# Weight chunks split, waited for and released by halves of their columns, with a third buffer for raw chunks

## The diff under test

The splits of a chunk are done in two halves of 128 columns on both engines, and each half counts up `chunk_ready`. Where a product is formed by halves of the columns (all but v, pw and wo), TensorE waits for the half that it is about to use and counts up `half_done` (for pin, `item_done`) after the first; the split of the first half of chunk n then waits only for the first half of the product of chunk n - 2. A third `stage` buffer is added; the load of chunk n waits for the split of chunk n - 3, and the third load is issued in the first part, behind two waits of its own. To make room, `two_rows` lives for a shorter time, `inv_count` becomes two buffers with two loads, and `merged` is placed before `rows`. The diff, cut to the parts that the program's order depends on:

```diff
--- before.py
+++ after.py
@@ -50,7 +50,8 @@
           + [("bgg", j) for j in range(4)] + [("wpp", j) for j in range(4)] + [("wpg", j) for j in range(4)]
           + [("wo", j) for j in range(4)])
 CHUNK_AT = {c: n for n, c in enumerate(CHUNKS)}
-STAGES = 2
+STAGES = 3
+HALF = CHUNK // 2
 
 
 RING = 4
@@ -72,6 +73,16 @@
 def taken_out(n):
 
     return sum(eng == ITEMS[n][2] for _, _, eng in ITEMS[:n + 1])
+
+
+def by_halves(n):
+
+    return CHUNKS[n][0] not in ("v", "pw", "wo")
+
+
+def halves_counted(n):
+
+    return sum(by_halves(i) and CHUNKS[i][0] != "pin" for i in range(n + 1))
 
 
 def last_item(n):
@@ -202,6 +212,7 @@
     KW = 4
     kw_place = [place(f"kw_{n}{s}", [P, DK], START, TAIL, F32R) for s in range(KW) for n in ("hi", "lo")]
     kw_hi, kw_lo = [a for a, _ in kw_place[0::2]], [a for a, _ in kw_place[1::2]]
+    two_rows = buf("two_rows", [P, P], START, TAIL, F32R)
     k_shift = buf("k_shift", [P, DK], START, TAIL, F32R)
     m_part = [buf(f"m_part{s}", [P, DK], START, TAIL) for s in range(2)]
 
@@ -225,9 +236,10 @@
 
 
     part = 4 * KT * CHUNK
-    stage = [buf(f"stage{s}", [P, KT, CHUNK], KEYS, OUT, at=wk_at + part * s) for s in range(STAGES)]
+    stage = [buf(f"stage{s}", [P, KT, CHUNK], KEYS, OUT, at=wk_at + part * s) for s in range(2)]
     w_hi = [buf(f"w_hi{s}", [P, KT, CHUNK], KEYS, OUT, F32R, at=at) for s, at in enumerate((wk_at + 2 * part, h_place[0][1]))]
     w_lo = [buf(f"w_lo{s}", [P, KT, CHUNK], KEYS, OUT, F32R, at=at) for s, at in enumerate((wk_at + 3 * part, h_place[2][1]))]
+    stage.append(buf("stage2", [P, KT, CHUNK], KEYS, OUT, at=la_place[0][1] + 1120))
     lr_own = buf("lr_own", [P, OWN], KEYS, KEYS, F32R, at=wlr_at)
     shift_part = [buf(f"shift_part{s}", [P, DK], KEYS, QUERIES) for s in range(2)]
     z_own = [buf(f"z_own{d}", [P, HEADS, OWN + 1], KEYS, STATES) for d in range(2)]
@@ -316,7 +328,7 @@
         "m_done", "m_fwd_added", "m_part_ready", "m_bwd_added"))
     stage_done = {s: sem(f"stage_done{s}") for s in range(TAIL, Y_GLA)}
     chunk_loaded = [sem(f"chunk_loaded{s}") for s in range(STAGES)]
-    chunk_hi, chunk_ready = sem("chunk_hi"), sem("chunk_ready")
+    chunk_hi, chunk_ready, half_done = sem("chunk_hi"), sem("chunk_ready"), sem("half_done")
     item_done, act_took, dve_took = sem("item_done"), sem("act_took"), sem("dve_took")
     lr_own_done, lr_own_hi, lr_own_ready = (sem(n) for n in (
         "lr_own_done", "lr_own_hi", "lr_own_ready"))
@@ -457,7 +469,7 @@
             def load_chunk(n):
 
                 if n >= STAGES:
-                    sp.wait_ge(chunk_ready, n - STAGES + 1)
+                    sp.wait_ge(chunk_ready, 2 * (n - STAGES + 1))
                 sp.dma_start(stage[n % STAGES][:, :, :], chunks_d[n]).then_inc(chunk_loaded[n % STAGES], 16)
 
             def load_wk(i):
@@ -493,6 +505,9 @@
                     sp.wait_ge(k_done, FAR)
                     load_chunk(0)
                     load_chunk(1)
+                    sp.wait_ge(suffix_done, FAR)
+                    sp.wait_ge(acc_summed, 3 * SLOTS)
+                    load_chunk(2)
                 if it + 2 < TILES:
                     load_xt(it + 2)
                 if it % 2 == 0 and it // 2 + 1 < SLOTS + 1:
@@ -504,10 +519,12 @@
                 if it % 2 and it // 2 + 1 < SLOTS:
                     load_bias(it // 2 + 1)
             load_gk(SLOTS + 1)
-            for n in range(2, len(CHUNKS)):
+            for n in range(3, len(CHUNKS)):
                 if CHUNKS[n] == ("pin", 0):
                     begin_stage(sp, POOLED)
-                    sp.dma_start(inv_count[:, :, :], row_spread(count_d.rearrange("g t -> (g t)"), P)).then_inc(count_loaded, 16)
+                    for i in range(2):
+                        counts = count_d[2 * i:2 * i + 2].rearrange("g t -> (g t)")
+                        sp.dma_start(flat(inv_count[i][:, :, :]), row_spread(counts, P)).then_inc(count_loaded, 16)
                 load_chunk(n)
                 if CHUNKS[n] == ("wpg", 0):
                     begin_stage(sp, Y_GLA)
@@ -708,16 +725,16 @@
             def h_own(k, cols):
                 return h_own_hi[:, k, cols], h_own_lo[:, k, cols]
 
-            def chunk(name, j):
+            def chunk(name, j, half=1):
 
                 n = CHUNK_AT[name, j]
-                pe.wait_ge(chunk_ready, n + 1)
+                pe.wait_ge(chunk_ready, 2 * n + half + 1)
                 return w_hi[n % 2], w_lo[n % 2]
 
             def channel_product(name, j, rhs, n_cols=OWN, items=1, ready=None):
 
-                w = chunk(name, j)
                 for m in range(2):
+                    w = chunk(name, j, m)
                     if items == 2 or m == 0:
                         bank = ring(ITEM_AT[name, 2 * j + m if items == 2 else j])
                     at = 0 if items == 2 else OWN * m
@@ -725,8 +742,8 @@
                         if ready is not None and m == 0:
                             ready(k)
                         last = three(bank[:, at:at + n_cols], [a[:, k, P * m:P * m + P] for a in w], rhs(k), k == 0, k == KT - 1)
-                    if items == 2 and m == 0:
-                        last.then_inc(item_done, 1)
+                    if m == 0:
+                        last.then_inc(item_done if items == 2 else half_done, 1)
                 last.then_inc(item_done, 1)
 
             def own_logits(d):
@@ -959,9 +976,15 @@
 
             def split_chunk(n):
                 act.wait_ge(chunk_loaded[n % STAGES], 16 * (n // STAGES + 1))
-                if n >= 2:
-                    act.wait_ge(item_done, last_item(n - 2) + 1)
-                act.activation(w_hi[n % 2][:, :, :], stage[n % STAGES][:, :, :], ACT.Copy).then_inc(chunk_hi, 1)
+                for i in range(2):
+                    if n >= 2 and i == 0 and CHUNKS[n - 2][0] == "pin":
+                        act.wait_ge(item_done, last_item(n - 2))
+                    elif n >= 2 and i == 0 and by_halves(n - 2):
+                        act.wait_ge(half_done, halves_counted(n - 2))
+                    elif n >= 2:
+                        act.wait_ge(item_done, last_item(n - 2) + 1)
+                    cols = slice(HALF * i, HALF * i + HALF)
+                    act.activation(w_hi[n % 2][:, :, cols], stage[n % STAGES][:, :, cols], ACT.Copy).then_inc(chunk_hi, 1)
 
             def bwd_share(n):
 
@@ -1301,9 +1324,11 @@
                     last.then_inc(h_full, 1)
 
             def split_chunk(n):
-                dve.wait_ge(chunk_hi, n + 1)
-                dve.tensor_tensor(w_lo[n % 2][:, :, :], stage[n % STAGES][:, :, :], w_hi[n % 2][:, :, :].bitcast(F32),
-                                  ALU.subtract).then_inc(chunk_ready, 1)
+                for i in range(2):
+                    cols = slice(HALF * i, HALF * i + HALF)
+                    dve.wait_ge(chunk_hi, 2 * n + i + 1)
+                    dve.tensor_tensor(w_lo[n % 2][:, :, cols], stage[n % STAGES][:, :, cols], w_hi[n % 2][:, :, cols].bitcast(F32),
+                                      ALU.subtract).then_inc(chunk_ready, 1)
 
             def fwd_share(n):
```

More of the change, by code:

```diff
@@ L144, in build_program @@
     lr_shift = buf("lr_shift", [P, 1], START, OUT)
-    two_rows = buf("two_rows", [P, P], START, OUT, F32R)
     one_col = buf("one_col", [P, 1], START, OUT)
@@ L246, in build_program @@
     state = buf("state", [P, HEADS, 2, HEAD_V], STATES, ATTEND, by_pe=True)
-    inv_count = buf("inv_count", [P, GROUPS, OWN], POOLED, ATTEND)
+    inv_count = [buf(f"inv_count{i}", [P, GROUPS // 2, OWN], POOLED, ATTEND) for i in range(2)]
     u = buf("u", [P, KT, OWN_H], POOLED, GATES, at=u_at)
@@ L267, in build_program @@
     a_lo = buf("a_lo", [P, KT, OWN], GATES, Y_POOL, F32R)
+    merged = buf("merged", [P, KT, OWN], Y_POOL, Y_GLA)
     rows = [buf(f"rows{i}", [P, D], Y_POOL, Y_GLA) for i in range(2)]
     gate_row = buf("gate_row", [P, D], Y_GLA, OUT)
-    merged = buf("merged", [P, KT, OWN], Y_POOL, Y_GLA)
     y_gla = [buf(f"y_gla{s}", [P, 2, OWN], Y_GLA, Y_GLA) for s in range(2)]
@@ L1721, in _ @@
             begin_stage(pool, POOLED)
-            pool.wait_ge(count_loaded, 16)
+            pool.wait_ge(count_loaded, 32)
             steps = 0
@@ L1742, in _ @@
                 pool.wait_ge(pool_step, steps)
-                pool.tensor_tensor(total, total, inv_count[:, g, :].unsqueeze(1).broadcast_to([P, 2, OWN]), ALU.mult).then_inc(pool_step, 1)
+                pool.tensor_tensor(total, total, inv_count[g // 2][:, g % 2, :].unsqueeze(1).broadcast_to([P, 2, OWN]), ALU.mult).then_inc(pool_step, 1)
                 steps += 1
```

## The computation

```python
h = rms_norm(x, g_pre[l]) * (1.0 + scale) + shift
proj = h @ w_in[l]
(p_in, p_gate, q, k, v, gla_gate, lr_f, lr_b, bg_pool, bg_gla) = jnp.split(proj, split_idx, axis=-1)
pooled = multiscale_pool(p_in)
a = jnp.einsum('bsgc,gcd->bsgd', pooled, pool_w[l]).reshape(b, s, POOL_WIDTH) * pool_scale[l]
y_pool = (a * jax.nn.silu(p_gate)) @ w_proj_pool[l]
...
o_f = gla_chunked(q, k, v, la_f, True)
o_b = jnp.flip(gla_chunked(jnp.flip(q, 1), jnp.flip(k, 1), jnp.flip(v, 1), jnp.flip(la_b, 1), False), 1)
o = rms_norm((o_f + o_b).astype(x.dtype), gla_norm_g[l]).reshape(b, s, GLA_VALUE_WIDTH)
y_gla = (o * jax.nn.silu(gla_gate)) @ w_proj_gla[l]
merged = jax.nn.sigmoid(bg_pool) * y_pool + jax.nn.sigmoid(bg_gla) * y_gla
out = merged @ w_out[l]
x = x + gate * rms_norm(out, g_post[l])
```

## Where the time went without the edit

| | before |
|---|---|
| median of 3 runs, us | 642.84 (633.98, 642.84, 647.96) |
| the profiled execution's own time, us | 635.59 |
| its span on the slowest core, us | 634.0 (cores 623.1 to 634.0) |
| TensorE (matmul) busy | 563.5 us, 89% |
| VectorE busy | 418.7 us, 66% |
| ScalarE busy | 315.1 us, 50% |
| GpSimd busy | 268.1 us, 42% |
| all splits of chunks, ScalarE w_hi, VectorE w_lo | 78.4 us and 106.0 us, 41 each |
| granted TensorE clock, mean of the core | 0.940 |

### One profiled run, no edit

One profiled execution on the slowest core, in us unless ns is written; L12 is line 12 of the kernel. 1 busy time (PEld: TensorE's weight loads), 2 busy tenths in 40 slices (PEclk: granted clock), 3 DMA queues, 4 the chain that ended last, 5 costly groups with the idle time before them and its releaser, 6 DMA issues.

```text
span 634.0 us, 10541 instructions; the slowest of 8 cores (623.1 to 634.0 us)
## 1 busy us (share of the span) xinstructions
PE 563.5 (89%) x3516; PEld 499.0 (79%) x3516; DVE 418.7 (66%) x526; ACT 315.1 (50%) x444; POOL 268.1 (42%) x174
## 2 busy tenths in 40 slices
PE   3779979999999999987687989998999898979993
PEld 0346768888888888767587989998999898979993
DVE  1455678878888788777996874455555667354662
ACT  2225656767676766545525551344666543422432
POOL 1005216565565656444993760593000556460000
PEclk9877899999999999978887989998999998999997
DMA  7993233434334352402233312544333576683511
GB/s 238 330 342 137 67 133 101 148 112 141 118 119 135 107 159 83 140 16 84 67 132 110 125 40 101 192 135 133 99 110 126 203 263 212 197 309 146 199 68 66
DMA packets 19540, 91.02 MB, mean 144 GB/s; under 512 B 3216, under 2 KB 3216, under 8 KB 12704
## 3 DMA queue, kind: packets, MB, share of 16 engines
q1 hardware_dynamic: 18624, 85.12, 39.7%
q0 software_dynamic: 576, 4.19, 1.9%
q10 hardware_dynamic: 288, 1.05, 0.5%
HBM read 89.30 MB, written 1.05 MB: 143 GB/s over the span
## 4 chain that ended last, share of the span: by engine, by line
PE 61%; DVE 11%; DMA 8%; ACT 6%; issue 6%; POOL 5%; SPq 1%; ACTq 1%; DVEq 0%; POOLq 0%
PE ps L704 9%; PE ps L705 9%; PE ps L706 9%; DMA ada_w<-ada 4%; PE ps L643 4%; PE ps L645 3%; PE ps L644 3%; PE ps L590 3%; PE ps L592 3%; PE ps L591 3%; DVE w_lo L1305 3%; POOL shift_part L1699 3%; POOL m_sum L1702 2%; PE ps L580 2%; DMA stage<-chunks 2%
## 5 line engine op out<-in xcount | busy, mean ns | idle before, releaser
L1305 DVE TENSOR_TENSOR w_lo<-stage,w_hi 128x2048 fp32r<-128x2048 f32 x41 | 106.0, 2587 | 89.3 <-ACT w_hi L964 89.1
L964 ACT ACTIVATE w_hi<-stage 128x2048 fp32r<-128x2048 f32 x41 | 78.4, 1912 | 121.2 <-PE ps L706 112.5
L704 PE MATMUL ps<-h_own_hi,w_hi 128*128 128x256 f32 (+1 forms) x384 | 113.6, 296 | 9.5 <-DVE w_lo L1305 8.1
L1664 POOL TENSOR_TENSOR m_sum<-m_sum,m_part 128x512 f32<-128x512 f32 x63 | 85.3, 1368 | 65.4 <-ACT m_part L973 65.3
L705 PE MATMUL ps<-h_own_lo,w_hi 128*128 128x256 f32 (+1 forms) x384 | 112.0, 292 | 0.0
L706 PE MATMUL ps<-h_own_hi,w_lo 128*128 128x256 f32 (+1 forms) x384 | 111.8, 291 | 0.0
L704 PEld LDWEIGHTS ps<-h_own_hi,w_hi 128*128 128x128 f32 x384 | 76.4, 199 | 10.8 <-issue 10.6
L706 PEld LDWEIGHTS ps<-h_own_hi,w_lo 128*128 128x128 f32 x384 | 76.2, 199 | 0.0
L705 PEld LDWEIGHTS ps<-h_own_lo,w_hi 128*128 128x128 f32 x384 | 76.1, 198 | 0.1
L973 ACT ACTIVATE m_part<-ps,scale_bwd 128x512 f32<-128x512 f32 x56 | 38.0, 685 | 40.5 <-DVE m_sum L1318 30.7
L643 PE MATMUL ps<-kw_hi,xn_hi 128*128 128x512 f32 x112 | 46.5, 415 | 4.8 <-ACT m_part L973 2.6
(11 more groups left out here) (260 smaller groups left out, 1554.7 us busy)
## 6 DMA issues: line engine op xcount, KB each, us to landing
stage<-chunks SPq DMA_DIRECT2D x41, 1024.0 KB, 5.8
xs<-xr SPq DMA_DIRECT2D x17, 512.0 KB, 5.9
ada_w<-ada SPq DMA_DIRECT2D x8, 1024.0 KB, 14.5
xt<-xt SPq DMA_DIRECT2D x16, 512.0 KB, 7.3
xr_s<-xr SPq DMA_DIRECT2D x13, 512.0 KB, 4.8
gate_w<-ada POOLq DMA_DIRECT2D x4, 1024.0 KB, 5.9
gk_in<-gk SPq DMA_DIRECT2D x9, 256.0 KB, 6.3
wk_in<-wk SPq DMA_DIRECT2D x4, 512.0 KB, 20.8
```

Of the source, the lines that this page charges most:

```text
L704: pe.matmul(bank, lhs[0], rhs[0], start=first, stop=False)
L964: act.activation(w_hi[n % 2][:, :, :], stage[n % STAGES][:, :, :], ACT.Copy).then_inc(chunk_hi, 1)
L1305: dve.tensor_tensor(w_lo[n % 2][:, :, :], stage[n % STAGES][:, :, :], w_hi[n % 2][:, :, :].bitcast(F32), ALU.subtract).then_inc(chunk_read ...
L1664: pool.tensor_tensor(m_sum[1][:, c, :], m_sum[1][:, c, :], m_part[n % 2][:, :], ALU.add).then_inc(m_bwd_added, 1)
```

## On the chip

The edit saved 1.2% of the run time.

| | before | after |
|---|---|---|
| median of 10 runs each, us | 634.56 | 627.83 |
| ratio of the times, 95% interval | | 0.9881 [0.9843, 0.9918] |
| spans of the 8 cores in the profiled execution, us | 623.1 to 634.0 | 618.5 to 626.4 |
| profiled execution's own time, us | 635.59 | 628.03 |
| VectorE busy, us | 418.7 | 439.0 |

By the ratio the kernel is 1.2% faster, about 7.5 us; the medians of all ten runs are 6.7 us apart. With ten runs instead of three, before itself stands at 634.6 and not at 642.8 us.

A forecast was written before the change was run, and what follows sets the result against it. From about 296 us the kernel was taken as a row of own products on TensorE, improvable only where splits or loads are the last wait. 12 + 3 - 1 = 14 us off 642.8 gave 629 us, between 617 and 641.

The forecast's parts named there:

- The splits fit behind the products where TensorE is full: Between 450 and 500 us: a 4.2 us split fits behind a 6.0 us product, so the change brings nothing there.
- Eight waits of 2.4 us for a split fall to 0.9 us each: Own products from about 296 us: TensorE's 19.3 us in 8 waits for splits shrinks by 12 us.
- 1 us for all such losses: Waits for VectorE, in the chains of the scores and at the end: 1 us of the gain lost again.
- The price, a second fixed cost per split: Halved splits on ScalarE and VectorE: a second fixed cost each, on engines held not to be the limit; no size given.
- The third buffer hides a late load: Product waiting until after 567 us for an 11.19 us load: about 4.4 us can go, counted within the 19.3 us.
- 3 to 4 us of clock come back as the gaps close: Matmuls after long waits: half clock loses about 1.5 us per wait; 3 to 4 us return, 3 in the sum.
- The two waits ahead of the third load hold up the halo's loads: First part, shared load queue: halo loads delayed; with VectorE's delays, time about 643 us; within 2% had 0.42.
- The strongest way to the other side: Held-up halo loads and many small splits delaying VectorE's other work: about 643 us, nothing gained; within 2% had 0.42.

## Review

### Why the prediction was right in the direction and twice too large in the size

The forecast was 14 us off, from 642.8 to 629 us; by the ratio the kernel came out 7.5 us faster, with a median of 627.8 us. That the absolute number is so near is luck: the median of the three times first measured of the kernel before (642.8 us) stood 8 us above the median of all ten (634.6 us). What counts is the difference, and that was half of the forecast.

The stretches below are named by the chunks of weights in their order: k, q, v, pin, gg and pg in turn, bgp, pw, bgg, wpp, wpg, wo; "k to v" runs from the first product with a k chunk to the first with a v chunk. Their lengths are means of the 8 cores in one traced execution.

- *The splits fit behind the products where TensorE is full, and the change brings nothing there.* Right: 49.60 of 50 us busy between 450 and 500 us before, 49.64 after.
- *Eight waits of 2.4 us for a split fall to 0.9 us each, 12 us gone.* This is the term that was mis-sized. TensorE's waits for w_lo, the second step of a split, fell from 19.3 to 15.1 us on the slowest core and from 19.3 to 14.8 us in the mean. In k to v they did not fall, 8.2 us before and 8.5 us after on the slowest core, where the one before the second q product grew from 1.3 to 3.5 us; there a wait for gk_split, which VectorE also writes, grew from 1.5 to 4.7 us. The sum had set 1 us for all such losses. Counting every gap over 0.4 us from the first k product on, TensorE's idle time fell from 27.4 to 24.1 us in the mean of the cores, 3.2 us and not 12.
- *The price, a second fixed cost per split, falls on engines that are not the limit.* This step failed. Between the first k and the first v product VectorE is the limit: it runs w_lo, sums, logits and a scan one after another, with 1.3 us of idle time on the slowest core before and after. The price is not a fixed 0.15 us: beside GpSimd's work each pair took 4.0 to 4.3 us where one instruction had taken 2.3 to 3.0. That stretch grew from 40.6 to 43.7 us on every core. With w_lo of those four chunks in one instruction again, it was 41.6 us; with two instructions over unbroken rows, 43.6 to 44.3 us. So the cost is the number of w_lo instructions that must take turns with GpSimd. The Trainium skill, SBUF — State Buffer, section "Who interferes with whom", says that a VectorE instruction with two inputs in SBUF, as w_lo's is, contends with a GpSimd instruction that reads SBUF, and its section "SBUF: two separate sides" that whoever starts first holds the shared pair of ports for the whole instruction. By that rule every cut gives GpSimd one more chance to go first; the traces agree, with halves of w_lo that took up to 3.5 us in the mean of the cores instead of 1.2 us, and with GpSimd's 3.1 us falling to 2.1 us. No run here varied the number of inputs.
- *The third buffer hides a late load, some 4.4 us on the slowest core.* It went, but not by the buffer alone: wpp to wpg fell from 27.0 us in the mean, 29.1 us on the slowest core, to 23.7 us on all cores, though one load took 15.0 us. With the third buffer and whole splits it was 25.5 us.
- *3 to 4 us of clock come back as the gaps close.* The sum took 3, and 2.5 us came: from the first k product on, TensorE's busy time for the same matmuls fell from 297.0 to 294.5 us in the mean of the cores. The mean granted clock, between the levels of 1.2 and 2.4 GHz, rose from 0.946 to 0.950 of full speed.
- *The two waits ahead of the third load hold up the halo's loads.* Not seen: the k products start at 294.2 us before and 293.0 us after in the mean, and each core by itself between 290 and 297 us in both.
- *The strongest way to the other side: small splits delay VectorE's other work, and nothing is gained.* The mechanism came true between k and v, for 3.1 us; elsewhere more was gained than that.

The main cause of the 7.5 us is that TensorE stops less for splits in the later stretches. The halves do part of that by themselves: bgp to pw fell from 25.9 to 23.5 us, and with halves but only two raw buffers it was 23.4 us. The larger part, wpp to wpg from 27.0 to 23.7 us, takes both: with the halves alone it was 28.6 us, with the third buffer alone 25.5 us.

As a whole, neither part brings the gain alone. With the halves alone the time was that of before, ratio 1.0004 [0.9973, 1.0035]. They lose 3.1 us in k to v, and where a load is late the raw chunk is not there when `w_hi` comes free: ScalarE waited for loads for 57.6 us in 12 waits on the slowest core, against 8.7 us in 2 before. With the third buffer alone the ratio was 0.9954 [0.9929, 0.9979]: no split waits for a load, but TensorE waits 18.5 us for w_lo in the mean, against 19.3 us before. With both it was 0.9881 [0.9843, 0.9918]. From this gain VectorE takes back 3.1 us in k to v.

In the mean of the cores the span fell by 6.9 us: 3.2 us of TensorE's idle time, 2.5 us of its busy time, and 1.2 us ahead of the first k product, which no run explains. Not isolated is how the halves' share divides between the earlier start and the earlier release.

### What to carry to other kernels

An earlier release of a buffer is worth only as much as the stage behind it is ahead: before splitting a wait in halves, look at what the producer will wait for next, and deepen that buffer in the same change. And price a cut instruction by its neighbours: beside a busy GpSimd two halves of a w_lo took up to 4.3 us where the whole had taken 2.3 us, so cut where VectorE has idle time and leave whole what stands on a stretch where VectorE is full.

### What the runs showed of the hardware that was not expected

- A two-input VectorE instruction of 128x2048 float32 took 2.29 us without GpSimd and 3.06 us in the mean where GpSimd was busy for over half of it; two of 128x1024 took 2.44 us and 4.4 us together. The cut itself costs 0.15 us, the extra turns 2 us in the mean. The longest half took 4.65 us, beside a GpSimd instruction of 128x2048 that takes 3.6 us.
- Which of the two engines pays depends on the cut: with whole instructions GpSimd's 1.5 us instruction took 3.1 us, with halves 1.3 to 2.1 us. Over the kernel VectorE's busy time rose by 20.3 us and GpSimd's fell by 10.5 us.
- A 1 MB load of weights took from 4.7 to 15.0 us in one execution; the slowest was issued at 552 us, while four other loads of 0.5 or 1 MB, which took 12 to 16.5 us, were in flight. With two raw buffers two late ones in a row (9.87 and 13.45 us on the chain) cost the slowest core 11.8 us of TensorE's time.
